# Reordering copies and subtractions on ScalarE and VectorE in a two-layer decoder trunk

**Profile.** How to read it: one execution, slowest core, us unless ns; L and a number is a source line. 1 busy time by engine, 2 the same in 40 slices (tenths; PEclk the granted TensorE clock), 3 DMA queues, 4 the chain that set the end, 5 groups by cost and what they waited for, 6 DMA issues and landing times.

```text
span 1017.4 us, 12030 instructions
## 1 busy us (share of the span) xinstructions
PE 976.6 (96%) x4462; PEld 797.1 (78%) x4462; DVE 654.8 (64%) x875; ACT 511.8 (50%) x838; POOL 94.4 (9%) x150
## 2 busy tenths in 40 slices
PE   5699999999999999998999999999999999999998
PEld 4588888888877888786778878877887888888776
DVE  5976887786875224748986765665577477421835
ACT  6634455545563223646556556455554675331722
POOL 1102101101000002302100011010101000000500
PEclk9899999999999999999999999999999999999999
DMA  9748749549272432422838374664738164142122
GB/s 329 195 170 216 178 156 245 149 140 256 59 205 81 172 124 85 185 83 83 222 151 207 109 182 124 166 155 135 191 119 210 60 149 161 70 179 83 41 83 83
DMA packets 25050, 152.48 MB, mean 150 GB/s; under 512 B 3105, under 2 KB 4257, under 8 KB 8481
## 3 DMA queue, kind: packets, MB, share of 16 engines
q1 hardware_dynamic: 18800, 106.63, 27.6%
q0 software_dynamic: 6192, 45.09, 22.9%
HBM read 147.51 MB, written 4.19 MB: 149 GB/s over the span
## 4 chain that ended last, share of the span: by engine, by line
PE 81%; DVE 8%; ACT 5%; issue 3%; POOL 2%; DMA 1%; POOLq 0%; DVEq 0%; ACTq 0%
PE bank L2006 16%; PE bank L2009 16%; PE bank L2008 16%; PE bank L1934 8%; PE bank L1936 8%; PE bank L1935 8%; DVE w_lo L1270 3%; ACT w_hi L694 1%; ACT square L660 1%; PE bank L2224 1%; DVE raw L1277 1%; PE bank L2228 1%; DMA raw<-in_slots 1%; PE bank L2206 1%; PE bank L2182 1%
## 5 line engine op out<-in xcount | busy, mean ns | idle before, releaser
L2006 PE MATMUL bank<-w_hi,l_hi 128*128 128x512 f32 x840 | 346.2, 412 | 19.9 <-DVE bank L1364 9.2
L1270 DVE TENSOR_TENSOR w_lo<-raw,w_hi 128x1024 fp32r<-128x1024 f32 x210 | 247.8, 1221 | 156.8 <-ACT w_hi L694 156.3
L2009 PE MATMUL bank<-w_hi,l_lo 128*128 128x512 f32 x840 | 330.6, 394 | 0.0
L2008 PE MATMUL bank<-w_lo,l_hi 128*128 128x512 f32 x840 | 330.0, 393 | 0.0
L694 ACT ACTIVATE w_hi<-raw 128x1024 fp32r<-128x1024 f32 x210 | 210.5, 1055 | 62.9 <-DMA raw<-in_slots 40.6
L2006 PEld LDWEIGHTS bank<-w_hi,l_hi 128*128 128x128 f32 x840 | 159.1, 189 | 59.6 <-issue 22.3
L2009 PEld LDWEIGHTS bank<-w_hi,l_lo 128*128 128x128 f32 x840 | 159.0, 189 | 34.5
L2008 PEld LDWEIGHTS bank<-w_lo,l_hi 128*128 128x128 f32 x840 | 159.2, 190 | 32.2 <-issue 1.0
L1235 DVE TENSOR_TENSOR w_lo<-raw,w_hi 128x1024 fp32r<-128x1024 f32 x52 | 61.3, 1220 | 115.2 <-ACT w_hi L649 115.1
L649 ACT ACTIVATE w_hi<-raw 128x1024 fp32r<-128x1024 f32 x52 | 52.3, 1057 | 130.5 <-PE bank L1936 119.4
L1934 PE MATMUL bank<-w_hi,y_hi 128*128 128x512 f32 x224 | 90.8, 405 | 0.2 <-DVE y_lo_end L1446 0.2
(11 more groups left out here) (215 smaller groups left out, 1082.4 us busy)
## 6 DMA issues: line engine op xcount, KB each, us to landing
raw<-in_slots SPq DMA_DIRECT2D x86, 1024.0 KB, 6.8
raw<-in_slots POOLq DMA_DIRECT2D x43, 1024.0 KB, 9.1
h<-in_x SPq DMA_DIRECT2D x8, 512.0 KB, 6.2
out<-h SPq DMA_DIRECT2D x4, 512.0 KB, 4.5
h<-out SPq DMA_DIRECT2D x4, 512.0 KB, 6.5
out<-h SPq DMA_DIRECT2D x8, 256.0 KB, 2.0
p_sb<-in_p SPq DMA_DIRECT2D x2, 512.0 KB, 4.3
g_post<-in_g_rows SPq DMA_DIRECT2D x2, 512.0 KB, 5.5
```

The costliest lines, as they stand in the source:

```text
L1270: dve.tensor_tensor(w7_lo[:, ring(g), c], raw7[:, source(*STEPS[g]), c], w7_hi[:, ring(g), c].bitcast(F32), ALU.subtract).then_inc(w7_lo_r ...
L2006: pe.matmul(dst[:, :], left_hi, w7_hi[:, r, c], start=(first and k == 0), stop=False, skip_group_check=True)
L2008: pe.matmul(dst[:, :], left_hi, w7_lo[:, r, c], start=False, stop=False, skip_group_check=True)
L2009: done = pe.matmul(dst[:, :], left_lo, w7_hi[:, r, c], start=False, stop=(k == 3), skip_group_check=True)
```

**Old kernel.**

- median of 3 runs: 1019.44 us (1019.13 to 1022.93)
- profiled execution, its own time: 1019.13 us
- its span in the profile: 1017.4 us
- TensorE busy: 976.6 us (96%)
- VectorE busy: 654.8 us (64%)
- ScalarE busy: 511.8 us (50%)

**Reference program.**

```python
def mlstm_mixer(xn, w_in, b_if, mh_g, w_out):
    proj = xn @ w_in
    q, k, v, o, z, gif = jnp.split(proj, ODD_SPLITS, axis=-1)
    ...
    def chunk_step(carry, xs):
        ...
        c_new = decay[..., None, None] * c_st + jnp.einsum('blh,blhk,blhv->bhkv', w, k_c, v_c)
    ...
    num = (inter_scale[..., None] * jnp.einsum('bnthk,bnhkv->bnhtv', q, c_all)
           + jnp.einsum('bnhts,bnshv->bnhtv', p_mat, v))
    ...
    y = hc * jax.nn.sigmoid(o) * jax.nn.silu(z)
    return y @ w_out

def reference(x, p, pre_g, post_g, ple_g, w_ple, w_ple_gate, ...):
    h = x
    for i in range(DEPTH):
        xn = rmsnorm(h, pre_g[i])
        y = conv_gmlp_mixer(xn, ...) if i % 2 == 0 else mlstm_mixer(xn, ...)
        h = h + rmsnorm(y, post_g[i])
        gate = jax.nn.sigmoid(rmsnorm(h, ple_g[i]) @ w_ple_gate[i])
        h = h + gate * (p[i] @ w_ple[i])
    return h
```

**Modification.** Four reorderings. In query/value units ScalarE copies the last head tile (`num_copy(x, 3, 7)`) after the two bank copies `b_copy` of the same step, not before them, and VectorE makes the first state of head x+1 (`make_state(x + 1, 0, 7)`) after the split of step 2, not before it. In the even units after the first, and in the output-gate units, VectorE makes the first half of the fifth sum (`s5_make(u, 0)`) after the gate work of step 5, not directly behind the split. No operation is added or taken away.

```diff
@@ -1142,9 +1142,9 @@
                 if k == 1:
-                    num_copy(x, 3, 7)
                     for tp in range(2):
                         b_copy(u, tp)
+                    num_copy(x, 3, 7)
                     scale_rows(x + 1, 6)
@@ -1497,8 +1497,6 @@
                     lo(k - 5)
-                if k == 5:
-                    s5_make(u, 0)
                 if k == 0:
@@ -1530,6 +1528,7 @@
                             z_make(u, a_of, tp, tp, a_free)
                         else:
                             wide_silu(u, a_of, tp, tp, a_free)
+                    s5_make(u, 0)
                 if k == 6:
@@ -1835,7 +1834,7 @@
                 if k == 2:
-                    make_state(x + 1, 0, 7)
+                    pass
                 if k == 3:
@@ -1848,6 +1847,7 @@
                 if k == 2:
+                    make_state(x + 1, 0, 7)
                     c_make(u, 0)
                     probs(x + 1, 6)
                     make_state(x + 1, 1, 7)
```

**Outcome.** Change in run time: +2.4%.

The changed kernel takes 1044.63 us (median of 4 runs, 1042.83 to 1045.1), the kernel before 1019.37 us beside it: a ratio of 1.0236, 95% interval 1.021 to 1.0262. It is slower by 25 us. The profiled execution took 1042.66 us, with a span of 1040.9 us.

A forecast was written before the change was run, and what follows sets the result against it. TensorE was taken to bound the kernel (976.6 of 1017.4 us busy). State copy 11.8, fifth sums 3.5 and 1.9, and clock 2 summed to 19 us, giving 1038.6 us, range 1030 to 1046 in 8 cases of 10.

The forecast's parts named there:

- the state copy has too little slack: Query/value units after the first: copy behind the split costs TensorE 5.2 us, saves 1.3; 11.8 us in three units.
- the wait for the third product's bank would go: Three query/value units after the first: TensorE's wait of 1.30 us behind VectorE's split and subtraction is saved in each.
- the moved fifth sums cost in most units: Fifth sum behind other VectorE work delays TensorE: 3.5 us over six units, 1.9 over four output-gate units.
- The clock: Waits of over 4 us may drop the clock; 2 us added for one such drop among three waits.
- The other side: State copy has slack, moved sums fill idle time, only three waits of 1.30 us vanish: 1015.5 us; faster given 0.03.

**Why the prediction was right, and which term was too small.**

The main cause of the 25 us is the copy of a head's first state: in the three query/value units after the first it was put behind a weight split of 2.36 us on VectorE, while TensorE's second state product waits for it. With that move alone the kernel went from 1020.76 to 1035.66 us, 1.6 of the 2.4%.

- **That the state copy has too little slack** was foretold and held: before, it ended at 588.65 us in the second of these units, 0.74 us ahead of the product that needs it, and the move made it more than 5 us later. The prediction reckoned that the copy would end at the split's end plus 0.4 us, that TensorE would lose 5.2 us, with the share of the copy of the last head tile that ScalarE now makes later, and that it would get back an old wait of 1.3 us for the bank of the third product, which stood behind the same split: 11.8 us in three units. Measured: 3.2 us ahead of the first state product, 12.1 ahead of the second, 4.3 got back, so 11.0 us. The copy's input was ready and VectorE idle for 2.68 us ahead of the split; an engine that works in program order cannot use such a gap for an operation that stands later. The Trainium skill, page "Perfetto Trace Analysis", section "Tensor Engine Instruction (MATMUL, LD_WEIGHTS)", says that ScalarE, VectorE and GpSimd take their instructions strictly first in, first out; the trace agrees, with the copy at 598.75 us, where the split that started at 596.48 us comes to its end.
- **That the wait for the third product's bank would go** was right, and it was worth little: 1.3 us, three times. The wait was not removed but replaced by one of 3.8 us, twelve matmuls earlier.
- **That the moved fifth sums cost in most units** (VectorE now makes their first half behind the gate work, and TensorE's next product waits for it) held: 3.5 us was reckoned for the six even units and 3.8 measured, with waits of 0.46 to 1.16 us in five of them. The output-gate units were reckoned at 1.9 us and took 2.9. This term was too small: it measured half as much again. With these two moves alone the kernel went from 1020.76 to 1027.07 us.
- **The clock was the step that was mis-sized.** The prediction added 2 us, for one drop among the three waits for the state. The clock dropped behind all three, and the matmuls at half speed cost 1.4, 2.7 and 1.7 us: 5.8 us. That TensorE's idleness is the reason was shown by filling the wait with matmuls on zeros: the state was as late, the granted clock stayed at 1.00 instead of 0.50, and the kernel took 1.0171 times the time before (1037.24 us) instead of 1.0236 times. The granted 0.50 is the lower level, 1.2 of 2.4 GHz. The Trainium skill, page "TensorE: Matmul & The Clock Gate", section "Part 1: The HAM clock gate (the "warmup" mystery)", has it that "the default state is throttled, and activity releases the throttle"; both traces agree, with 0.50 behind the wait in which TensorE stood still and 1.00 behind the one that was filled.
- **The other side**, that only three waits of 1.3 us would vanish and 1015.5 us be reached, needed more slack in the state copy than the 0.74 us that it had.

The terms of the forecast add to 19.2 us and the trace shows 23.5, with 3.8 of the 4.3 us between in the clock. The measured 1044.63 us lies within the range of 1030 to 1046, near its upper end. The medians differ by 1.8 us more than the two profiled executions do (25.3 and 23.5), and no run tells where that lies.

The late copy of the last head tile counts little by itself: with it alone the kernel took 1022.15 us beside 1020.76, 0.17% with an interval of 0.03 to 0.3%. It makes TensorE wait 0.96 us in each of three units, and takes about 0.4 us off the wait of 1.3 us behind it.

**What to carry to other kernels.**

On an engine that works in program order, ask of each small operation who waits for it and how long; one of 0.4 us that a bound engine needs at once belongs ahead of a 2.4 us one that is needed two steps later, even if that delays something by 0.4 us. Before an operation is moved behind another one to end a wait sooner, follow what the moved operation itself releases: here the wait of 1.3 us went and one of 3.8 us came. And where a wait like these of 3.8 us on TensorE can't be avoided, price the slower clock behind it for every occurrence, not for some.

**What the hardware showed that was not expected.**

The granted clock fell behind every one of three waits of 3.8 us, while it had stayed at 1.00 behind the waits of 1.3 us in the same place; and for the same length of wait the loss differed by a factor of two (1.4, 2.7 and 1.7 us). Matmuls with a stationary block of only 16 columns, of zeros, were enough to hold it at 1.00, so that adding 3.6 us of useless work in three places made the kernel some 6.6 us faster.

For waits of about 2 us the length alone did not tell. Two of them stand in the traces of both the kernel before and the kernel with the filled waits, and neither is touched by the change: one of 2.5 us for the low part of a weight (up to 493.46 us in the kernel before) and one of 1.88 us (up to 519.15 us). In the kernel before the clock stayed at 1.00 behind the first and fell to 0.50 behind the second (stretch from 520 to 522 us). With the filled waits it fell to 0.50 behind the first (498 to 500 us), and behind the second the matmuls took 0.39 us.
